# VectorE's convolution taps ahead of its gate products, chunk 0's odd jobs on other engines, and GpSimd's long operations in two halves

## The chip, the cores and the metric

One Trainium2 chip; the program runs on all 8 of its cores, which don't talk to each other. The engines of a core are TensorE (PE, with its weight loads PEld), VectorE (DVE), ScalarE (ACT), GpSimd (POOL) and the DMA queue of SyncE (SP). The metric is the time of the slowest core in microseconds, as the median of several runs.

## What is computed

One inference step of a two-layer decoder. The part around the change is the recurrent branch of layer 0 over 2048 tokens:

```python
hn = rmsnorm(x, norm_g[l])
u, g_main, q_mem, g_mem = jnp.split(hn @ w_in[l], ...)      # projection
uc, cbuf = causal_conv(u, conv0[l], conv_w[l], conv_b[l])   # 4 taps
r = sigmoid(block_diag(uc, wa) + ba); i = sigmoid(block_diag(uc, wx) + bx)
log_a = -LRU_C * r * softplus(-lam); a = exp(log_a)
h = associative_scan(a, sqrt(-expm1(2 * log_a)) * (i * uc)) # recurrence
```

Behind it come attention over 256 memory rows, the gates and the output projection of layer 0, and layer 1 with a sliding-window attention in place of the recurrence; then the final norm.

## The kernel before

Every core holds a window of the prompt that ends at its own 256 tokens, and runs the recurrence over it in 5 chunks (4 of 416 columns, a last one of 388). Channels lie on partitions, in KT = 8 tiles of 128. A step n is tile i = n % 8 of chunk c = n // 8; there are STEPS = 40 steps, and LAST = 32 is the first of the last chunk. Each fp32 product is made of three passes in a rounded format: a high part, which ACT copies (L776 and L792 `w_hi`, L769 `x_hi`), and a low part, which is raw minus high, mostly by POOL (helper L1450, for `w_lo`, `x_lo` and all later `z_lo`, `mn_lo`). Weights of the input projection are first multiplied by the norm's gain, by DVE (L1054) for items 0 to 5 and by POOL (L1458) for items 6 and 7. In chunk 0 this work is done once, next to the projection, 8 items in all; later chunks reuse the 8 pairs.

What one step n does, engine by engine, in program order:

- PE: `project(n)`, 24 products (L468) that wait for tap 3 of tile n - 3; in chunk 0 for `w_lo` of item n, at the first tile of a chunk for the parts of `x_lo` as they are read. Then `gate_products(n - 2)` (L520), which wait for tap 3 of that tile and for `q2` of tile n - 4. At i = 6 the sum over partitions of the next chunk's squares (L527), which waits for POOL's tree.
- ACT: `gate_functions(n - 2)` (L808 to L815), `first_tap(n)` (L822), in chunk 0 `w_hi` of item n + 3, at i = 3, 4 the next chunk's `x_hi`, at every fourth step the square roots (L828) between two loads of its function table.
- DVE: `u_out(n)` (L1128, the projection times the row's norm), `input_gate` and `one_less_square` of tile n - 3 (L1152 `m`, L1158 `q`; the second waits for POOL's `a` of that tile), in chunk 0 the gain of item n + 3 and at n = 4 the sign of the sinks (L1378, L1379), then taps 1 to 3 of tile n - 1 (L1145), then the scan of tile n - 10 (L1168). At i = 5 it makes a quarter of the next chunk's `x_lo` (L1064), at i = 7 and 0 the reciprocals (L1081).
- POOL: the carry of a scan (L1544), `drop` (L1525), the scan's input (L1531 `m`), the square of a (L1513 `a`, tile n - 2), in chunk 0 `w_lo` of item n + 3 and two gains, at i = 1, 2 the next chunk's squares (L1479), at i = 3 their sums by pairs (L1486), at i = 4 the tree's top (L1491, L1492), at i = 4, 5, 6 three quarters of `x_lo`.

Each engine runs its list in order and waits on semaphores.

Of the kernel before, what the change touches and what calls it, by code (L numbers as in the profile page):

```python
# [22 lines left out]
CONV_W = 4  # L23
# [25 lines left out]
WARM_UP = 30  # L49
GAIN_U_BY_POOL = (6, 7)  # L50
AHEAD = 4
# [78 lines left out]
class Mem:  # L130


    def __init__(self, nc, ctx):
# [14 lines left out]
        self.kw, self.vw = F("kw", [128, W]), F("vw", [128, W])  # L148
        eps = F("eps", [128, 2])
        self.eps, self.spare = eps[:, 0:1], eps[:, 1:2]  # L150
        self.ah0 = F("a_h0", [128, 1])
# [113 lines left out]
def build(nc, A, outs):  # L265
    with ExitStack() as ctx:
# [9 lines left out]
        w_ld = [sem(f"w{s}_ld") for s in range(SLOTS)]  # L276
        cache_ld = sem("cache_ld")

# [5 lines left out]

        wu_g, wu_g_pool, wu_hi, wu_lo0, wu_lo, x_hi, x_lo0, x_lo = (sem(n) for n in "wu_g wu_g_pool wu_hi wu_lo0 wu_lo x_hi x_lo0 x_lo".split())
        u_done, u_ev, conv0, conv, uc_ready, g_done, act_own, act_done, a2_ready, m1_ready, q2_ready, root_done, b_ready, scan_done, carried = (
# [469 lines left out]
        def act_program(act):  # L756
# [14 lines left out]
            def input_weights(i):  # L771
                if i in GAIN_U_BY_POOL:
                    act.wait_ge(wu_g_pool, i - 5)
                else:
                    act.wait_ge(wu_g, i + 1)
                f(m.w_hi[i][:, :, :], m.w_raw[i][:, :, :], ACT.Copy).then_inc(wu_hi, 1)  # L776
# [185 lines left out]
            rms(1, m.rs[0][:, :])  # L962
            input_weights(2)

            for n in range(STEPS + 2):
# [5 lines left out]
                if n < STEPS:  # L971
                    first_tap(n)
                if n < 5:
                    input_weights(n + 3)
                if n == LAST + 2:
# [72 lines left out]
        def dve_program(v):  # L1048
# [316 lines left out]
            for n in range(END):  # L1365
                c, i = divmod(n, KT)
                if i == 0 and 0 < c <= NPRE:
                    inverse_part(c, 1)
                if n < STEPS:
                    u_out(n)  # L1370
                if BEHIND <= n < STEPS + BEHIND:
                    input_gate(n - BEHIND)
                    one_less_square(n - BEHIND)
                if n == STEPS + 2:
                    inverse(SS_MEM, m.rm[:, :])
                if n == 4:
                    v.wait_ge(sink_ld, 32)
                    nc.vector.tensor_scalar(m.nsink_bc[:, :], m.nsink_bc[:, :], -1.0, None, ALU.mult)  # L1378
                    nc.vector.tensor_scalar(m.nsink8[:, :], m.nsink8[:, :], -1.0, None, ALU.mult)  # L1379
                if n < 3:  # L1380
                    gain(n + 3)
                if 1 <= n <= STEPS:
                    for k in range(1, CONV_W):
                        conv_tap(n - 1, k)
                for s in scan_at(n):
                    scan(s)
                if n >= STEPS:
                    query(n - STEPS)
                if n == STEPS + 2:
                    memory_low()  # L1390
                if c < NPRE and i == 7:
                    inverse_part(c + 1, 0)
                if c < NPRE and i == 5:
                    v.wait_ge(x_hi, 2 * c + 4)
                    b, e, w = (c + 1) % 2, slice(KT - 2, KT), xwidth(c + 1)
                    low(m.x_lo[b][:, e, 0:w], m.x_raw[b][:, e, 0:w], m.x_hi[b][:, e, 0:w], x_lo0)
                stream_gain(n - (STEPS - AHEAD - 1))
                weights(n - (STEPS - AHEAD + 1))
# [47 lines left out]
        def pool_program(g):  # L1446
            tt, own = nc.gpsimd.tensor_tensor, Chain(g, sem("pool_chain"))

            def low(dst, raw, hi, done):
                tt(dst, raw, hi.bitcast(F32), ALU.subtract).then_inc(done, 1)  # L1450

            def input_weights(i):
                g.wait_ge(wu_hi, i + 1)
                low(m.w_lo[i][:, :, :], m.w_raw[i][:, :, :], m.w_hi[i][:, :, :], wu_lo)

            def gain(i):
                w_loaded(g, i)
                tt(m.w_raw[i][:, :, :], m.w_raw[i][:, :, :], bc(m.prm[:, :, R_G], 128), ALU.mult).then_inc(wu_g_pool, 1)  # L1458

# [13 lines left out]
            def squares(c, h):  # L1473
# [4 lines left out]
                for e in (slice(4 * h, 4 * h + 2), slice(4 * h + 2, 4 * h + 4)):  # L1478
                    last = tt(m.sq[:, e, 0:n], m.x_raw[c % 2][:, e, 0:n], m.x_raw[c % 2][:, e, 0:n], ALU.mult)  # L1479
                last.then_inc(sq_done, 1)  # L1480

            def square_pairs(c, h):
                n, k = xwidth(c), 4 * h
                x = m.sq[:, :, 0:n]
                g.wait_ge(sq_done, 2 * c + h + 1)
                tt(x[:, k:k + 2, :], x[:, k:k + 2, :], x[:, k + 2:k + 4, :], ALU.add).then_inc(tree, 1)  # L1486

# [109 lines left out]
            for n in range(END):  # L1597
# [7 lines left out]
                if 2 <= n < STEPS + 2:  # L1605
                    a_square(n - 2)
                if n < 5:
                    input_weights(n + 3)
                if n in (1, 2):
                    gain(n + 5)  # L1610
                if n in (LAST + 3, LAST + 4):
# [179 lines left out]
```

## Time and profile before

| | us |
|---|---|
| median of 3 runs | 661.64 (660.83 to 661.93) |
| the profiled execution, as timed | 660.27 |
| its span on the slowest core, core 0 | 658.5 |
| PE busy | 602.3 (91%) |
| DVE busy | 441.4 (67%) |
| ACT busy | 410.9 (62%) |
| POOL busy | 469.9 (71%) |
| mean granted TensorE clock, core 0 | 0.962 of full |

Read the busy shares first, then the clock by slices, then where PE stands idle and on whom it waits. A duration in a row of DVE or POOL may hold time in which the instruction had been started but had no access yet to what it reads: the same form then shows two lengths.

### The profile page before, as it was taken

Reading aid. Unit: us, or ns where it says so; the run is one execution under the profiler, and the core shown is the slowest. Engines: PE = TensorE matmul, PEld = TensorE weight load, DVE = VectorE, ACT = ScalarE, POOL = GpSimd, SP = SyncE. Lnnn points to the kernel's source line nnn. Section 1 sums busy time; section 2 is a strip of 40 time slices with the busy share of each in tenths; the row PEclk is TensorE's granted clock in tenths of the full one; section 3 lists DMA queues with packets and bytes.
Section 4 is the critical chain, followed back from the end, with each engine's and each line's share of the span. In section 5 each row is a group of like instructions: output and inputs, shape, how many; then the busy total and the mean of one; then the engine's idle time right before and its main releaser. Section 6 shows DMA issues by size and latency. Waiting matters only on the chain.

```text
span 658.5 us, 10102 instructions; the slowest of 8 cores (655.4 to 658.5 us)
## 1 busy us (share of the span) xinstructions
PE 602.3 (91%) x3804; PEld 535.7 (81%) x3804; DVE 441.4 (67%) x678; ACT 410.9 (62%) x700; POOL 469.9 (71%) x368
## 2 busy tenths in 40 slices
PE   9896999899899899793999998999899998998993
PEld 7785887787678688593999988999899997887893
DVE  6557778998998999887467675210941567999113
ACT  4485979779779799972366464342555534767520
POOL 1799578879878739999633678779499734464692
PEclk9897999899999999798899998999989988999998
DMA  8800200200200232132453242435645531222301
GB/s 232 277 1 0 106 1 0 106 1 0 99 1 0 97 97 98 62 129 96 161 196 125 92 169 92 167 129 186 196 158 185 162 125 65 97 87 75 115 14 65
DMA packets 19152, 66.96 MB, mean 102 GB/s; under 512 B 2464, under 2 KB 4384, under 8 KB 18720
## 3 DMA queue, kind: packets, MB, share of 16 engines
q1 hardware_dynamic: 19104, 66.32, 30.2%
q8 instruction: 30, 0.49, 0.3%
q14 instruction: 18, 0.15, 0.1%
HBM read 62.86 MB, written 3.46 MB: 101 GB/s over the span
## 4 chain that ended last, share of the span: by engine, by line
PE 38%; DVE 20%; POOL 16%; ACT 14%; issue 9%; DMA 2%; SPq 0%; DVEq 0%; ACTq 0%; POOLq 0%
PE bank L551 13%; PE bank L698 12%; PE bank L468 7%; POOL w_lo L1450 3%; DVE uc L1145 3%; DVE tg L1214 2%; POOL m L1531 2%; ACT P L890 2%; PE bank L520 2%; POOL x_lo L1450 2%; ACT thr L808 2%; DMA x_raw<-in_x 2%; POOL a L1513 2%; DVE h L1168 1%; DVE kvn_raw L1176 1%
## 5 line engine op out<-in xcount | busy, mean ns | idle before, releaser
L1450 POOL TENSOR_TENSOR w_lo<-w_raw,w_hi 128x1024 fp32r<-128x1024 f32 x84 | 213.4, 2556 | 75.8 <-ACT w_hi L792 72.2
L468 PE MATMUL bank<-x_hi,w_hi 128*128 128x420 f32 (+1 forms) x312 | 116.5, 373 | 3.1 <-POOL w_lo L1450 1.7
L468 PE MATMUL bank<-x_lo,w_hi 128*128 128x420 f32 (+1 forms) x312 | 110.8, 355 | 0.0
L468 PE MATMUL bank<-x_hi,w_lo 128*128 128x420 f32 (+1 forms) x312 | 110.7, 355 | 0.0
L792 ACT ACTIVATE w_hi<-w_raw 128x1024 fp32r<-128x1024 f32 x82 | 84.8, 1050 | 32.6 <-DVE w_raw L1061 23.8
L468 PEld LDWEIGHTS bank<-x_hi,w_hi 128*128 128x128 f32 x312 | 59.7, 191 | 27.8 <-issue 22.8
L1145 DVE SCALAR_TENSOR_TENSOR uc<-bank,prm,uc 128x416 f32<-128x416 f32 (+1 forms) x120 | 77.1, 642 | 2.5
L1513 POOL TENSOR_TENSOR a<-aa 128x416 f32<-128x416 f32 (+1 forms) x40 | 44.8, 1121 | 38.6 <-ACT bank L815 38.6
L808 ACT ACTIVATE thr<-bank,dvp 64x416 f32<-64x416 f32 (+1 forms) x80 | 47.9, 599 | 34.6 <-PE bank L520 33.5
L698 PE MATMUL bank<-z_hi,w_hi 128*128 128x388 f32 (+1 forms) x192 | 61.0, 318 | 2.9 <-POOL z_lo L1450 2.8
L468 PEld LDWEIGHTS bank<-x_lo,w_hi 128*128 128x128 f32 x312 | 59.9, 192 | 1.5 <-issue 0.5
L468 PEld LDWEIGHTS bank<-x_hi,w_lo 128*128 128x128 f32 x312 | 59.6, 191 | 1.1
L698 PE MATMUL bank<-z_lo,w_hi 128*128 128x388 f32 (+1 forms) x192 | 60.5, 315 | 0.0
L698 PE MATMUL bank<-z_hi,w_lo 128*128 128x388 f32 (+1 forms) x192 | 60.2, 314 | 0.0
L551 PE MATMUL bank<-x1n_hi,w_hi 128*128 128x260 f32 x192 | 56.7, 295 | 0.0
L551 PE MATMUL bank<-x1n_lo,w_hi 128*128 128x260 f32 x192 | 55.2, 288 | 0.0
L551 PE MATMUL bank<-x1n_hi,w_lo 128*128 128x260 f32 x192 | 55.1, 287 | 0.0
L520 PE MATMUL bank<-uc,bd 64*64 64x416 f32 (+1 forms) x320 | 38.6, 554 | 17.1 <-DVE uc L1145 17.1
L551 PE MATMUL bank<-mn_hi,w_hi 128*128 128x256 f32 x128 | 39.0, 305 | 10.2 <-POOL w_lo L1450 8.6
L551 PE MATMUL bank<-x_hi,w_hi 128*128 128x388 f32 x128 | 45.3, 354 | 1.4 <-DVE tg L1204 1.4
L1531 POOL TENSOR_TENSOR m<-m,q 128x416 f32<-128x416 f32 (+1 forms) x40 | 45.8, 1146 | 0.0
L1450 POOL TENSOR_TENSOR z_lo<-zf,z_hi 128x256 fp32r<-128x256 f32 (+2 forms) x24 | 22.5, 944 | 31.4 <-ACT z_hi L909 31.2
(214 smaller groups left out, 1588.5 us busy)
## 6 DMA issues: line engine op xcount, KB each, us to landing
w_raw<-in_w SPq DMA_DIRECT2D x90, 512.0 KB, 3.5
x_raw<-in_x SPq DMA_DIRECT2D x8, 840.0 KB, 8.3
mn_raw<-in_mem_T SPq DMA_DIRECT2D x2, 1024.0 KB, 5.2
x_raw<-in_x SPq DMA_DIRECT2D x2, 784.0 KB, 6.6
x_res<-in_x_res SPq DMA_DIRECT2D x1, 1552.0 KB, 8.2
ks<-in_cache_k SPq DMA_DIRECT2D x2, 512.0 KB, 5.0
vs<-in_cache_v SPq DMA_DIRECT2D x2, 512.0 KB, 5.8
out_mem_k<-mem_kT SPq DMA_DIRECT2D x2, 512.0 KB, 3.3
```

The costliest lines, as they stand in the source:

```text
L468: last = mm(U[n % 3][:, 0:w], a[i][:, k, :], b, start=(k == 0 and q == 0), stop=(k == KT - 1 and q == 2))
L520: last = mm((GR, GI)[g][q % 2][o:o + 64, 0:w], m.bd[e, i, g, :], x[e, 0:w], start=True, stop=True)
L551: last = mm(m.bank[p % 2][:, 0:n], a[s][:, k, :], b[:, k, o:o + n], start=(k == 0 and q == 0), stop=(k == KT - 1 and q == 2))
L698: last = mm(m.bank[p % 2][:, 0:w], a[s][:, b, :], z[l][:, k, :], start=(k == 0 and q == 0), stop=(k == NI - 1 and q == 2))
L792: f(m.w_hi[j % SLOTS][:, :, :], m.w_raw[j % SLOTS][:, :, :], ACT.Copy).then_inc(w_hi, 1)
L808: last = f(thr[e, 0:w], GR[q % 2][o, 0:w], ACT.Tanh, bias=m.dvp[o, i, 2:3], scale=0.5)
L890: last = f(P[0:r, b, 0:n], src, ACT.Exp, bias=m.negm[0:r, s, b:b + 1], scale=MEM_SCALE if kind in ("m", "sm") else 1.0, accum_out=m.sums[0 ...
L1145: stt(x, u[:, k + 1:k + 1 + w], prm(i, R_CW + k), x, ALU.mult, ALU.add).then_inc(*((conv, 1) if k < 3 else (uc_ready, 1)))
L1214: stt(g, m.th[0][i % 2][:, :], 1.0, g, ALU.add, ALU.mult).then_inc(g_ready, 1)
L1450: tt(dst, raw, hi.bitcast(F32), ALU.subtract).then_inc(done, 1)
L1513: tt(m.a2[q % 3][:, 0:w], a, a, ALU.mult).then_inc(a2_ready, 1)
L1531: last = tt(b, b, m.q2[:, s % RING, 0:w], ALU.mult)
```

## The change

1. DVE's step: the gain of a weight item and the three taps now stand right behind `u_out`, ahead of `input_gate` and `one_less_square`.
2. The gains of items 6 and 7 go from POOL to DVE. A table `U_ITEMS` puts items 3 and 4 into step 0, and 5, 6, 7 into steps 1, 2, 3 on all three engines.
3. The sign of the sinks goes from DVE (step 4) to ACT (step 8).
4. ACT loads the table of Tanh by a one-column dummy before the loop.
5. POOL's `low` on three-dimensional tiles (all `w_lo`, `x_lo`, `mn_lo`), its squares and its sums by pairs are issued as two instructions of half the columns; the semaphore counts with the second.

```diff
-GAIN_U_BY_POOL = (6, 7)
+U_ITEMS = {0: (3, 4), 1: (5,), 2: (6,), 3: (7,)}
...
             input_weights(2)
+            f(m.spare2[:, 0:1], m.eps[:, 0:1], ACT.Tanh)
...
-                if n < 5:
-                    input_weights(n + 3)
+                if n == KT:
+                    act.wait_ge(sink_ld, 32)
+                    for x in (m.nsink_bc, m.nsink8):
+                        f(x[:, :], x[:, :], ACT.Copy, scale=-1.0).then_inc(sinks_turned, 1)
+                for j in U_ITEMS.get(n, ()):
+                    input_weights(j)
...
                     u_out(n)
+                if n == STEPS + 2:
+                    inverse(SS_MEM, m.rm[:, :])
+                for j in U_ITEMS.get(n, ()):
+                    gain(j)
+                if 1 <= n <= STEPS:
+                    for k in range(1, CONV_W):
+                        conv_tap(n - 1, k)
                 if BEHIND <= n < STEPS + BEHIND:
                     input_gate(n - BEHIND)
                     one_less_square(n - BEHIND)
-                if n == STEPS + 2:
-                    inverse(SS_MEM, m.rm[:, :])
-                if n == 4:
-                    v.wait_ge(sink_ld, 32)
-                    nc.vector.tensor_scalar(m.nsink_bc[:, :], m.nsink_bc[:, :], -1.0, None, ALU.mult)
-                    nc.vector.tensor_scalar(m.nsink8[:, :], m.nsink8[:, :], -1.0, None, ALU.mult)
-                if n < 3:
-                    gain(n + 3)
-                if 1 <= n <= STEPS:
-                    for k in range(1, CONV_W):
-                        conv_tap(n - 1, k)
...
+            def in_halves(dst, a, b, op):
+
+                n = dst.shape[1] // 2
+                for e in (slice(0, n), slice(n, 2 * n)):
+                    last = tt(dst[:, e, :], a[:, e, :], b[:, e, :], op)
+                return last
+
             def low(dst, raw, hi, done):
-                tt(dst, raw, hi.bitcast(F32), ALU.subtract).then_inc(done, 1)
+                if len(dst.shape) == 3:
+                    last = in_halves(dst, raw, hi.bitcast(F32), ALU.subtract)
+                else:
+                    last = tt(dst, raw, hi.bitcast(F32), ALU.subtract)
+                last.then_inc(done, 1)
...
-            def gain(i):
-                w_loaded(g, i)
-                tt(m.w_raw[i][:, :, :], m.w_raw[i][:, :, :], bc(m.prm[:, :, R_G], 128), ALU.mult).then_inc(wu_g_pool, 1)
...
-                    last = tt(m.sq[:, e, 0:n], m.x_raw[c % 2][:, e, 0:n], m.x_raw[c % 2][:, e, 0:n], ALU.mult)
+                    last = in_halves(m.sq[:, e, 0:n], m.x_raw[c % 2][:, e, 0:n], m.x_raw[c % 2][:, e, 0:n], ALU.mult)
...
-                tt(x[:, k:k + 2, :], x[:, k:k + 2, :], x[:, k + 2:k + 4, :], ALU.add).then_inc(tree, 1)
+                in_halves(x[:, k:k + 2, :], x[:, k:k + 2, :], x[:, k + 2:k + 4, :], ALU.add).then_inc(tree, 1)
...
-                if n < 5:
-                    input_weights(n + 3)
-                if n in (1, 2):
-                    gain(n + 5)
+                for j in U_ITEMS.get(n, ()):
+                    input_weights(j)
```

## Rows read from the trace of the kernel before

**Rows 1.** The page: busy time by engine, and the granted clock by slices.

```profile
PE 602.3 (91%) x3804; PEld 535.7 (81%) x3804; DVE 441.4 (67%) x678; ACT 410.9 (62%) x700; POOL 469.9 (71%) x368
...
PEclk9897999899999999798899998999989988999998
```

**Rows 2.** The chain that ended last, chunk 0: start, length, engine and line.

```profile
51.90 1.75 DVE neg_sinks L1378
53.65 1.91 DVE neg_sinks L1379
```

**Rows 3.** Timeline of PE, chunk 0: start, busy, instruction, [idle before <-releaser].

```profile
57.53 1.66 PE L520 MATMUL bank<-uc,bd 64*64 64x416 f32 x8 [5.14 <-DVE uc L1145]
...
65.99 0.97 PE L527 MATMUL bank<-sq,ones 128*128 128x420 f32 x2
```

**Rows 4.** Timeline of PE, chunks 1 to 3.

```profile
119.43 1.31 PE L520 MATMUL bank<-uc,bd 64*64 64x416 f32 x8 [2.00 <-DVE uc L1145]
...
169.04 0.93 PE L520 MATMUL bank<-uc,bd 64*64 64x416 f32 x8 [2.11 <-DVE uc L1145]
173.22 0.46 PE L468 MATMUL bank<-x_hi,w_hi 128*128 128x420 f32 x1 [0.77 <-POOL x_lo L1450]
181.64 0.93 PE L520 MATMUL bank<-uc,bd 64*64 64x416 f32 x8 [0.21 <-DVE uc L1145]
...
217.79 0.93 PE L520 MATMUL bank<-uc,bd 64*64 64x416 f32 x8 [1.54 <-DVE uc L1145]
221.74 0.45 PE L468 MATMUL bank<-x_hi,w_hi 128*128 128x392 f32 x1 [0.68 <-POOL x_lo L1450]
230.09 0.93 PE L520 MATMUL bank<-uc,bd 64*64 64x416 f32 x8 [0.57 <-DVE uc L1145]
```

**Rows 5.** Stretches: length, busy (count) of PE, PEld, DVE, ACT, POOL, clock, DMA.

```profile
57.50:61.80 4.30, 4.26 (x16) 2.85 (x17) 4.23 (x7) 2.51 (x5) 4.30 (x4) 0.50 0.00 0
...
119.40:123.40 4.00, 3.97 (x16) 2.82 (x17) 3.96 (x6) 3.87 (x6) 4.00 (x3) 0.57 0.94 366
...
149.90:173.20 23.30, 20.44 (x114) 16.45 (x110) 20.54 (x27) 22.02 (x30) 23.16 (x21) 1.00 0.20 66
```

**Rows 6.** Timeline of POOL, chunk 0 and steps 20 to 22.

```profile
22.22 8.02 POOL L1450 TENSOR_TENSOR w_lo<-w_raw,w_hi 128x1024 fp32r<-128x1024 f32 x3
33.80 2.38 POOL L1450 TENSOR_TENSOR w_lo<-w_raw,w_hi 128x1024 fp32r<-128x1024 f32 x1 [3.55 <-ACT w_hi L776]
...
62.78 1.77 POOL L1492 TENSOR_TENSOR sq<-sq 128x420 f32<-128x420 f32 x1
...
159.72 1.09 POOL L1492 TENSOR_TENSOR sq<-sq 128x420 f32<-128x420 f32 x1
...
166.38 1.98 POOL L1450 TENSOR_TENSOR x_lo<-x_raw,x_hi 128x840 fp32r<-128x840 f32 x1
...
171.18 1.99 POOL L1450 TENSOR_TENSOR x_lo<-x_raw,x_hi 128x840 fp32r<-128x840 f32 x1
```

**Rows 7.** Instructions of tile w_raw, chunk 0: count, ns min/median/max.

```profile
L1054 DVE TENSOR_TENSOR w_raw<-w_raw,prm x6: 1215/1226/2075, 10.4 to 36.0; 128x1024 f32<-128x1024 f32 x6
L1458 POOL TENSOR_TENSOR w_raw<-w_raw,prm x2: 1907/2406/2904, 36.1 to 45.3; 128x1024 f32<-128x1024 f32 x2
```

**Rows 8.** Timeline of DVE, the scans beside the two operations of rows 6.

```profile
168.90 1.64 DVE L1168 TENSOR_TENSOR_SCAN h<-aa,carry,m 128x416 f32<-128x416 f32 x1
...
173.87 1.48 DVE L1168 TENSOR_TENSOR_SCAN h<-aa,carry,m 128x416 f32<-128x416 f32 x1
```

**Rows 9.** Timelines behind the chunks: PE twice, POOL, DVE.

```profile
312.50 0.55 PE L551 MATMUL bank<-mn_hi,w_hi 128*128 128x256 f32 x1 [8.62 <-POOL w_lo L1450]
...
553.40 2.08 PE L605 MATMUL bank<-kT,qf 64*128 64x256 f32 x8 [2.33 <-ACT P L890]
...
578.53 2.36 POOL L1450 TENSOR_TENSOR w_lo<-w_raw,w_hi 128x1024 fp32r<-128x1024 f32 x1 [0.21 <-ACT w_hi L792]
...
578.56 2.35 DVE L1254 TENSOR_TENSOR row_stats<-row_stats,neg_sinks 128x4 f32<-128x4 f32 x1
```

More of the change, by code:

```diff
@@ L148, in __init__ @@
         self.kw, self.vw = F("kw", [128, W]), F("vw", [128, W])
-        eps = F("eps", [128, 2])
-        self.eps, self.spare = eps[:, 0:1], eps[:, 1:2]
+        eps = F("eps", [128, 3])
+        self.eps, self.spare, self.spare2 = eps[:, 0:1], eps[:, 1:2], eps[:, 2:3]
         self.ah0 = F("a_h0", [128, 1])
@@ L276, in build @@
         w_ld = [sem(f"w{s}_ld") for s in range(SLOTS)]
-        cache_ld = sem("cache_ld")
+        cache_ld, sinks_turned = sem("cache_ld"), sem("sinks_turned")
         st_mem, st_out, st_y = sem("mem_stored"), sem("states_stored"), sem("y_stored")
@@ L283, in build @@
         sq_done, mem_tree, tree, tree_top, ss_done, rt_done, r_ready = (sem(n) for n in "sq_done mem_tree tree tree_top ss_done rt_done r_ready".split())
-        wu_g, wu_g_pool, wu_hi, wu_lo0, wu_lo, x_hi, x_lo0, x_lo = (sem(n) for n in "wu_g wu_g_pool wu_hi wu_lo0 wu_lo x_hi x_lo0 x_lo".split())
+        wu_g, wu_hi, wu_lo0, wu_lo, x_hi, x_lo0, x_lo = (sem(n) for n in "wu_g wu_hi wu_lo0 wu_lo x_hi x_lo0 x_lo".split())
         u_done, u_ev, conv0, conv, uc_ready, g_done, act_own, act_done, a2_ready, m1_ready, q2_ready, root_done, b_ready, scan_done, carried = (
@@ L771, in input_weights @@
             def input_weights(i):
[L772 to L775, printed above, removed]
+                act.wait_ge(wu_g, i + 1)
                 f(m.w_hi[i][:, :, :], m.w_raw[i][:, :, :], ACT.Copy).then_inc(wu_hi, 1)
@@ L1431, in dve_program @@
             nc.vector.tensor_copy(m.kw[:, W - 1:W], m.kT[:, NF - 1:NF]).then_inc(kw_new, 1)
+            v.wait_ge(sinks_turned, 2)
             for i in range(KT):
```

## The prediction

> **What bounds the kernel now.** I read the page first: PE is busy 91% of the span, the others 62 to 71%, and the granted clock has dips [rows 1]. So time can go only where PE idles, where its clock falls after idling, or where a chain sets its start. Next the timeline of PE for its idle gaps, the chain for what stands ahead of them, the stretches for the clock, and then the timelines of POOL and DVE side by side, since both are what PE waits for.
>
> Chunk 0 has one large gap, 5.14 us ahead of a gate product, released by a tap [rows 3]. Ahead of that tap the chain has the two sign flips of the sinks, 1.75 and 1.91 us for 16 and 2 columns [rows 2]. For 4.3 us after the gap PE runs at the lower of its two levels, 0.50 of 2.4 GHz [rows 5]. Chunks 1 to 3 have the same pattern each: a gap of 2.00, 2.11 or 1.54 us ahead of a gate product, in two of them 0.77 and 0.68 us more in the projection that follows, released by POOL's `x_lo`, and 0.21 and 0.57 us at the end [rows 4]. So behind the tap that seems to bind, POOL is nearly as late.
>
> Third reading: how POOL and DVE disturb each other. A DVE gain takes 1.22 us, once 2.08 [rows 7]; that one began while POOL did the first of three queued `w_lo`. The three took 8.02 us, where one alone takes 2.38 [rows 6]: 1.0 us more than 3 x 2.34. I read it so: a DVE instruction that reads two operands from SBUF waits for POOL's current one, goes in ahead of the next that POOL has queued, and POOL then loses DVE's whole duration. The work on this shared path adds up. Halving POOL's instructions shortens DVE's wait and saves POOL nothing; a gain moved from POOL to DVE still costs POOL about 1.1 us (1.22 less overlap), not 0.
>
> **The change part by part.** *Halves.* A POOL operation of 420 columns takes 1.09 us, one of 840 takes 1.98 [rows 6]. Each starts some 0.05 before its predecessor's end, so two halves cost 2 x 1.04 against 1.94: 0.14 us per halved operation. Bounds: 0 and 0.20 (2 x 1.09 - 1.98). I take 0.14 for all.
>
> *Chunk 0, POOL.* POOL is busy without a break from 33.80 to the tree's end at 62.78 + 1.77 = 64.55, after 3.55 us idle on a `w_hi` [rows 6]. Removed: two gains, 1.91 + 2.90 = 4.8 [rows 7] (the 2.90 holds 0.95 lost to DVE). The idle time is used, since items 3 and 4 are offered in step 0: 3.55. Added: 7 `w_lo`, 4 squares, 2 sums and 2 early `x_lo` halved, 15 x 0.14 = 2.1; five gains on DVE that each now fall inside POOL's busy time, 5 x 1.05 less the 1.0 already there, 4.2. Net 4.8 + 3.55 - 2.1 - 4.2 = 2.0, so the tree ends at 62.6. The first `w_lo` that PE needs comes later (DVE's gain goes between its halves, 1.1, and the halves ahead add 0.3 to 0.5), but PE has that much room later in the chunk.
>
> *Chunk 0, PE.* With the taps ahead of the wait on POOL's `a`, and both sign flips gone, the 5.14 us gap goes. What is late next is the sum over partitions, which waits for the tree: 62.8 in place of 65.99 [rows 3], a gain of 3.2. PE, which would get there near 61, has a new gap of about 2 us there, and after a gap of 2.00 us PE ran 3.4 us at half clock (0.57 over 4.0 us, [rows 5]). That costs 1.7 at most; I take 1.5 for each new dip. Chunk 0: -3.2 + 1.5 = -1.7, from -7 (all of the gap and 2 us of slow clock go) to 0.
>
> *Chunks 1 to 3, the stretch of POOL.* From 149.90 to 173.20 POOL is busy for 23.16 of 23.30 us [rows 5], from the square `a` that ACT releases to the last `x_lo` that PE reads, for which it waits until 173.22 [rows 4]. Five halved operations lie in it, 2 sums and 3 `x_lo`: +0.7. And one more scan: before, the taps stood between `q` and the scan, so scans began at 168.90 and 173.87, after the `x_lo` of 166.38 (1.98 us) and 171.18 (1.99 us) had ended [rows 6, 8]. With the taps first, the scan follows `q` at once, 0.6 us behind POOL's `a`, and gets in between the halves of `x_lo`. The last of them, which used to run behind the stretch, is now inside: +0.75, from what such an entry cost before (L1492 at 62.78 took 1.77 us, 0.7 above its like, [rows 6]); from 0 to 0.9. The taps' 2.0 us leave the path to the gate product, but PE then only reaches the third pair of `x_lo` sooner and waits there. Per chunk +1.45, three times 4.35, less the gaps at 181.64 and 230.09 that a less delayed DVE closes, 0.21 + 0.57: +3.6. From -3 (DVE's relief reaches PE) to +6.
>
> *Chunks 1 to 3, the clock.* The two gaps of a chunk (2.11 + 0.77, 1.54 + 0.68) become one, of 3 to 4 us. Chunks 2 and 3 show 9 in every slice, where chunk 1's start shows 8 [rows 1], and the stretch above ran at 1.00 [rows 5]. The gaps of 5.14, 8.62 and 2.33 us [rows 3, 9] all lie in or next to slices of 8 or less [rows 1]. Chunk 1 pays already. +1.5 for each of two chunks: +3.0, from 0 to 4.5.
>
> *280 to 312.* POOL bounds again and ends with a `w_lo` for which PE waits 8.62 us [rows 9]; four operations in it are halved: +0.6, from 0 to 1.5.
>
> *Behind.* `w_lo` is halved everywhere. DVE's tiny operations of layer 1's attention wait for it, as the one at 578.56, 2.35 us beside a `w_lo` of 2.36 [rows 9]. Halves cut such a wait by 1.1. Six of them lie on the chain, but PE idles there only 2.33 us before 553.40 and less at four places behind: I take -3.0, from -5 to +0.5.
>
> *At nothing.* ACT's Tanh table comes into idle time ahead of its first tap; the two sinks copies at step 8 fall between PE-bound gate functions, and if that cover is gone cost 0.4. DVE's new wait for them stands in layer 1, hundreds of us later.
>
> Sum: -1.7 + 3.6 + 3.0 + 0.6 - 3.0 = +2.5 on the profiled 660.27 us, 662.8. That execution lies 1.4 below the median of the runs, 661.64, so the forecast is 664.1.
>
> One rule is weighed here. Rows 6 and 7 show a waiting DVE instruction going ahead of a queued POOL one. The Trainium skill (SBUF — State Buffer, Who interferes with whom) says that a DVE instruction with two SBUF inputs contends with a GpSimd instruction that reads SBUF, and that "issue order, not op shape, decides who blocks". By that rule a half that POOL queued before DVE came would go first, and the sum would be that of rival 3; the trace speaks against it in the one place shown.
>
> **The rivals.** *1, DVE sets the stretches, not POOL.* The case on the other side. DVE's waits halve (a scan takes 1.64 us for some 1.0 of work, [rows 8]), taps and `q` come earlier, POOL's extra falls into its idle time, and no new dip comes. Chunk 0 gives its full 7.1 (5.14 and 2 of slow clock), chunks 1 to 3 nothing, the part behind 3.0: -10.1, 651.5. It decides from the point where a stretch of POOL is 23.3 us or shorter. For it: DVE is what the profile names in six of eight gaps [rows 3, 4]. Against it: POOL's unbroken stretch and the 0.77 and 0.68 us on `x_lo`.
>
> *2, the clock stays up.* Gaps merge as said but no dip follows: 3.0 + 1.5 fewer, -2.0, 659.6. For it: 2.11 and 0.77 us within 5 us left the clock at 1.00.
>
> *3, halves bring DVE nothing.* POOL's queued half goes first. Then no scan joins the stretch (3 x 0.75 fewer), and the part behind gives 0: +3.2, 664.9.
>
> *4, longer dips.* The dip after the 5.14 us gap lasted 4.3 us beyond it [rows 5], 2.1 us of PE's time; as much after each of four gaps, chunk 1's too, is 4 x 0.6 and a second slice lost once: +3, 667.
>
> **How the numbers follow.** Forecast 0.42, rival 1 0.24, rival 2 0.20, rival 3 0.06, rival 4 0.08. A measurement of this kernel can tell 0.2%, 1.3 us, from no change. Slower than 662.9: 0.30 of the forecast's 0.42, rivals 3 and 4, together 0.43. Faster than 660.3: rival 1, 0.12 of rival 2, 0.02 of the forecast: 0.38. Same: 0.19. The range reaches to both: 650 to 669; the forecast's own is 661 to 668.
>
> **What would show it.** Right: the gap at 57.53 gone and one before the sum over partitions near 63; in chunks 1 to 3 one gap of 3 to 4 us released by `x_lo`, with a dip behind it; scans between the halves of `x_lo`; the time from the `a` after ACT to the last `x_lo` some 24.6 us in place of 23.2. Wrong: a stretch no longer than before, the clock at 1.00 through all chunks, or PE's gaps on `x_lo` under 1 us. The forecast also falls if PE's lateness at the first `w_lo` isn't made up in chunk 0, or if the gain in layer 1 is far from 3.

## The result, and the profile after

| | before | after |
|---|---|---|
| median of 6 runs, us | 661.42 (659.99 to 661.93) | 663.77 (663.52 to 663.96) |
| ratio | | 1.0039, 95% interval 1.0026 to 1.0051 |
| span of the profiled execution, slowest core, us | 658.5 | 661.8 |
| PE busy, us | 602.3 | 604.2 |
| DVE busy, us | 441.4 | 428.4 |
| POOL busy, us | 469.9 | 489.7 |

The change makes the kernel 0.4% slower; the forecast was 664.1. The total agrees better than its terms do, and the sections below are about the terms. Every ratio is of fast runs alone, without those in which a die shows a lower granted clock; two medians given with the experiments, 656.04 and 650.48, hold such slow runs and would be 0.2 lower without them. In the code after, lines stand a few places elsewhere: the projection is L469, the gate products L521, POOL's halves L1453, the scan L1171.

The page after: busy time by engine, and the granted clock by slices (as [rows 1]).

```profile
PE 604.2 (91%) x3804; PEld 537.2 (81%) x3804; DVE 428.4 (65%) x678; ACT 411.4 (62%) x703; POOL 489.7 (74%) x494
...
PEclk9998999799899999799799999999989998999998
```

The timeline of PE after, core 7, its idle gaps (as [rows 3, 4, 9]).

```profile
59.37 0.93 PE L521 MATMUL bank<-uc,bd 64*64 64x416 f32 x8 [1.96 <-DVE q L1161]
...
62.39 1.77 PE L528 MATMUL bank<-sq,ones 128*128 128x420 f32 x2 [2.09 <-POOL sq L1499]
...
124.14 0.72 PE L469 MATMUL bank<-x_hi,w_hi 128*128 128x420 f32 x1 [3.50 <-POOL x_lo L1453]
...
177.16 0.46 PE L469 MATMUL bank<-x_hi,w_hi 128*128 128x420 f32 x1 [3.50 <-POOL x_lo L1453]
...
228.18 0.45 PE L469 MATMUL bank<-x_hi,w_hi 128*128 128x392 f32 x1 [3.46 <-POOL x_lo L1453]
...
321.69 0.55 PE L552 MATMUL bank<-mn_hi,w_hi 128*128 128x256 f32 x1 [8.77 <-POOL w_lo L1453]
```

The 5.14 us gap of chunk 0 is gone, and the sum over partitions comes at 62.39 with a gap of 2.09 us before it. Chunks 1 to 3 have one gap of 3.5 us each, released by `x_lo`. That is the pattern that was forecast, but for one gap more: 1.96 us ahead of a gate product at 59.37.

Stretches of the kernel after, columns as in [rows 5]: behind the gaps at 62.39, 124.14, 177.16 and 228.18.

```profile
62.00:70.00 8.00, 7.61 (x23) 6.62 (x24) 2.86 (x5) 6.29 (x8) 8.00 (x11) 0.59 0.00 0
123.00:131.00 8.00, 6.86 (x24) 4.96 (x25) 5.02 (x7) 0.92 (x3) 4.52 (x8) 0.57 0.21 84
177.00:182.00 5.00, 4.83 (x20) 3.53 (x20) 2.61 (x4) 0.00 (x0) 3.55 (x8) 0.66 0.15 58
228.00:233.00 5.00, 4.82 (x21) 3.51 (x21) 2.91 (x6) 0.00 (x0) 3.58 (x8) 0.66 0.00 0
```

Each of these four gaps comes with a dip to the lower level of the clock. With a mean of 0.59 over 8 us the first lasts 2 x 0.41 x 8 = 6.6 us in this stretch and has begun a little ahead of it; in stretches of 0.5 us it goes from 61.8 to 68.6 and the second from 123.2 to 130.0, 6.8 us each. The other two last 2 x 0.34 x 5 = 3.4.

The dips are not the same on every core, and the time is that of the slowest. In this execution all 8 cores have a dip at each of the three gaps of 3.5 us. At the first it is 6.8 us on six cores and 3.4 on two. Around the sum over partitions, with 2.09 or 2.10 us of idle time ahead of it everywhere, it is 6.8 us on the four cores (0, 2, 6, 7) whose gap ahead of the gate product is 1.95 or 1.96 us. On the four where that gap is 0.51 to 0.53 us it is 3.4 us three times, and on core 3 there is none. A stretch of core 3:

```profile
56.00:70.00 14.00, 11.38 (x64) 8.93 (x62) 8.46 (x13) 10.80 (x16) 13.92 (x16) 1.00 0.02 3
```

To compare runs, the rest of the text uses intervals between five kinds of points on PE: P, the start of the second tile's projection near 24; S1 to S4, the sums over partitions of chunks 0 to 3 (L527); SM, the sum for the memory's rows, from the same line; M, the wait of 6 to 9 us on `w_lo` near 312; and the end. In us, each from the timeline of PE of the slowest core:

| | P to S1 | S1 to S2 | S2 to S3 | S3 to S4 | S4 to SM | SM to M | M to end |
|---|---|---|---|---|---|---|---|
| before | 41.4 | 45.9 | 49.5 | 49.4 | 51.3 | 50.5 | 346.0 |
| after | 37.4 | 49.0 | 53.0 | 51.5 | 53.6 | 52.2 | 340.1 |
| taps first alone | 42.0 | 48.7 | 50.5 | 50.4 | 50.8 | 50.2 | 346.6 |
| halves alone | 49.6 | 45.9 | 51.3 | 50.0 | 51.9 | 51.5 | 341.2 |
| after, POOL whole | 35.7 | 47.4 | 50.5 | 50.4 | 50.8 | 50.2 | 346.7 |
| after, taps last | 37.2 | 47.5 | 50.0 | 50.0 | 51.9 | 51.6 | 339.3 |
| moves alone | 35.7 | 46.4 | 49.5 | 49.4 | 51.2 | 50.7 | 346.2 |
| moves, halves behind | 36.6 | 46.4 | 49.3 | 49.6 | 51.3 | 51.4 | 340.3 |
| after, `x_lo` whole | 37.4 | 49.0 | 50.7 | 50.4 | 51.1 | 51.7 | 341.4 |
| after, filled gaps | 37.5 | 51.7 | 50.6 | 50.3 | 52.5 | 51.8 | 342.1 |

The change loses 8.9 us between P and M (3.9 gained up to S1, 12.8 lost behind it) and regains 5.9 behind M.

### The profile page after: what moved, and what is told of

Its sections match the earlier page's. It is cut to its first block, busy times and chain, and to the rows that moved or that the text cites. A ratio compares the mean times of both kernels' runs of the same rounds, so it can differ in the third digit from the quotient of the medians.

```text
span 661.8 us, 10231 instructions; the slowest of 8 cores (659.5 to 661.8 us)
## 1 busy us (share of the span) xinstructions
PE 604.2 (91%) x3804; PEld 537.2 (81%) x3804; DVE 428.4 (65%) x678; ACT 411.4 (62%) x703; POOL 489.7 (74%) x494
## 4 chain that ended last, share of the span: by engine, by line
PE 46%; POOL 25%; DVE 11%; ACT 11%; issue 5%; DMA 2%; SPq 0%; DVEq 0%; ACTq 0%; POOLq 0%
PE bank L552 16%; PE bank L699 12%; PE bank L469 9%; POOL w_lo L1453 7%; POOL x_lo L1453 4%; POOL sq L1453 4%; POOL m L1538 2%; PE bank L521 2%; POOL a L1520 2%; DMA x_raw<-in_x 2%; ACT P L888 1%; DVE kvn_raw L1179 1%; POOL z_lo L1460 1%; ACT thr L806 1%; POOL sq L1498 1%
## 5 line engine op out<-in xcount | busy, mean ns | idle before, releaser
L1453 POOL TENSOR_TENSOR w_lo<-w_raw,w_hi 128x512 fp32r<-128x512 f32 x168 | 232.4, 1414 | 61.4 <-ACT w_hi L790 61.4
L469 PE MATMUL bank<-x_hi,w_hi 128*128 128x420 f32 (+1 forms) x312 | 118.1, 379 | 12.3 <-POOL x_lo L1453 10.5
L469 PE MATMUL bank<-x_hi,w_lo 128*128 128x420 f32 (+1 forms) x312 | 112.2, 360 | 0.0
L469 PE MATMUL bank<-x_lo,w_hi 128*128 128x420 f32 (+1 forms) x312 | 112.1, 359 | 0.0
L469 PEld LDWEIGHTS bank<-x_hi,w_hi 128*128 128x128 f32 x312 | 60.4, 193 | 37.7 <-issue 22.7
L1520 POOL TENSOR_TENSOR a<-aa 128x416 f32<-128x416 f32 (+1 forms) x40 | 40.7, 1019 | 53.3 <-ACT bank L813 53.3
L469 PEld LDWEIGHTS bank<-x_lo,w_hi 128*128 128x128 f32 x312 | 60.6, 194 | 1.7 <-issue 0.7
L469 PEld LDWEIGHTS bank<-x_hi,w_lo 128*128 128x128 f32 x312 | 60.6, 194 | 1.2
L1453 POOL TENSOR_TENSOR x_lo<-x_raw,x_hi 128x420 fp32r<-128x420 f32 (+1 forms) x30 | 39.8, 1349 | 12.8 <-ACT sq L765 10.4
L521 PE MATMUL bank<-uc,bd 64*64 64x416 f32 (+1 forms) x320 | 38.5, 551 | 9.2 <-DVE q L1161 9.2
L552 PE MATMUL bank<-x_lo,w_hi 128*128 128x388 f32 x128 | 44.3, 346 | 0.0
```

The source lines that it names most:

```text
L469: last = mm(U[n % 3][:, 0:w], a[i][:, k, :], b, start=(k == 0 and q == 0), stop=(k == KT - 1 and q == 2))
L521: last = mm((GR, GI)[g][q % 2][o:o + 64, 0:w], m.bd[e, i, g, :], x[e, 0:w], start=True, stop=True)
L552: last = mm(m.bank[p % 2][:, 0:n], a[s][:, k, :], b[:, k, o:o + n], start=(k == 0 and q == 0), stop=(k == KT - 1 and q == 2))
L1453: last = tt(dst[:, e, :], a[:, e, :], b[:, e, :], op)
L1520: tt(m.a2[q % 3][:, 0:w], a, a, ALU.mult).then_inc(a2_ready, 1)
```

## The experiments

### Each part of the change alone, or taken out

**Taps first alone**, in the kernel before.

```diff
+                if 1 <= n <= STEPS:
+                    for k in range(1, CONV_W):
+                        conv_tap(n - 1, k)
                 if BEHIND <= n < STEPS + BEHIND:
                     input_gate(n - BEHIND)
...
-                if 1 <= n <= STEPS:
-                    for k in range(1, CONV_W):
-                        conv_tap(n - 1, k)
```

> The kernel before with one edit: VectorE's three taps stand ahead of input_gate and one_less_square in every step. Own theory (GpSimd's stretch grows by what a VectorE instruction takes from it, and one more scan gets in): chunk 0 gives 1 to 3 us, since the sign flips still stand in step 4; chunks 1 to 3 lose 0.75 us each for the scan and up to 1.5 us each for a clock dip behind a merged gap; nothing behind. Together 0 to +4 us, the a-to-last-x_lo stretch near 24.0 us in place of 23.3. Rival 1 (VectorE sets the stretches): 3 to 7 us faster, the stretch no longer than before. Rival 2 (the clock stays up): within 1 us of the kernel before.

Ratio to before 1.0045 (1.0032 to 1.0059), 3.0 us slower. But POOL's stretch from `a` to the last `x_lo` is 23.1 us and not longer. The timelines of POOL and DVE of this kernel, steps 21 and 22:

```profile
170.20 1.98 POOL L1450 TENSOR_TENSOR x_lo<-x_raw,x_hi 128x840 fp32r<-128x840 f32 x1
172.13 0.91 POOL L1544 COPY carry<-h 128x1 f32<-128x1 f32 x1
...
175.01 1.97 POOL L1450 TENSOR_TENSOR x_lo<-x_raw,x_hi 128x840 fp32r<-128x840 f32 x1
176.93 0.92 POOL L1544 COPY carry<-h 128x1 f32<-128x1 f32 x1
```

```profile
170.77 2.30 DVE L1168 TENSOR_TENSOR_SCAN h<-aa,carry,m 128x416 f32<-128x416 f32 x1
...
176.39 1.48 DVE L1168 TENSOR_TENSOR_SCAN h<-aa,carry,m 128x416 f32<-128x416 f32 x1
```

The scan at 170.77 waits until `x_lo` ends at 172.18 and then holds up the carry behind it, which takes 0.91 us in place of 0.18. The scan at 176.39 does the same, behind the last `x_lo`. So the loss is not a longer stretch. The largest part of it lies where a gain of 1 to 3 us was expected: P to S1 is not shorter (42.0 for 41.4), with a gap of 3.65 us ahead of the sum over partitions, and S1 to S2, behind a dip of 6.8 us, is 2.8 us longer. In chunks 1 and 2 it is 1.0 us each. PE's 2.11 and 0.77 us [rows 4] have become one gap of 2.63, less in sum, but with a dip of 3.4 us behind it. Before, only chunk 1 had a dip [rows 5], and that one lay ahead of the wait on `x_lo`, which took it up: chunk 1 with it is as long as chunk 2 without (49.5 and 49.4 us). A dip behind `x_lo` has no such wait after it to hide in.

**Halves alone**, in the kernel before.

```diff
...
             def low(dst, raw, hi, done):
-                tt(dst, raw, hi.bitcast(F32), ALU.subtract).then_inc(done, 1)
+                if len(dst.shape) == 3:
+                    last = in_halves(dst, raw, hi.bitcast(F32), ALU.subtract)
+                else:
+                    last = tt(dst, raw, hi.bitcast(F32), ALU.subtract)
+                last.then_inc(done, 1)
...
-                    last = tt(m.sq[:, e, 0:n], m.x_raw[c % 2][:, e, 0:n], m.x_raw[c % 2][:, e, 0:n], ALU.mult)
+                    last = in_halves(m.sq[:, e, 0:n], m.x_raw[c % 2][:, e, 0:n], m.x_raw[c % 2][:, e, 0:n], ALU.mult)
```

The sums by pairs are halved too.

> The kernel before with one edit: all of GpSimd's three-dimensional low parts, squares and sums by pairs in two halves. Own theory: 0.14 us per halved operation on GpSimd's path, so +0.7 us in each of chunks 1 to 3, +0.6 at the memory's w_lo, chunk 0 within 1.5 us, and 3 to 6 us less behind it where VectorE's small operations wait half as long: 1 to 3 us faster in all. Rival 1: 3 to 6 us faster and chunks 1 to 3 not longer. Rival 3 (the queued half goes first): 3 us slower, nothing gained behind.

Ratio 1.0082 (1.0069 to 1.0095), 5.4 us slower: a miss. The stretch (23.85 in place of 23.2 us) and the part behind M (4.8 us shorter) are as expected. S2 to S3 is 1.8 us longer in place of 0.7, with a dip of 6.8 us where there were 3.4 before, and chunk 0 loses 8.2. Its gap ahead of the gate products has grown from 5.14 to 13.62 us. The timelines of PE, DVE and POOL of this kernel:

```profile
64.88 1.67 PE L520 MATMUL bank<-uc,bd 64*64 64x416 f32 x8 [13.62 <-DVE uc L1145]
```

```profile
51.53 6.05 DVE L1378 TENSOR_SCALAR neg_sinks<-neg_sinks 128x16 f32<-128x16 f32 x1
57.50 5.40 DVE L1379 TENSOR_SCALAR neg_sinks<-neg_sinks 8x2 f32<-8x2 f32 x1
```

```profile
50.96 2.49 POOL L1453 TENSOR_TENSOR w_lo<-w_raw,w_hi 128x512 fp32r<-128x512 f32 x2
53.41 4.14 POOL L1453 TENSOR_TENSOR sq<-sq 128x420 f32<-128x420 f32 x4
57.51 0.19 POOL L1536 TENSOR_TENSOR aa<-aa,keep 128x1 f32<-128x1 f32 x1
57.65 0.88 POOL L1524 TENSOR_TENSOR a<-aa 128x416 f32<-128x416 f32 x1
58.49 2.48 POOL L1453 TENSOR_TENSOR w_lo<-w_raw,w_hi 128x512 fp32r<-128x512 f32 x2
60.93 1.95 POOL L1502 TENSOR_TENSOR sq<-sq 128x840 f32<-128x840 f32 x1
```

A flip of 16 columns that took 1.75 us before takes 6.05, another of 2 columns 5.40. The first lets five POOL instructions begin after it has been started, the second as many; each ends where a row of POOL ends (57.55, 62.88). A waiting DVE instruction did not go ahead of the next queued one here.

**The change with POOL's operations whole.**

```diff
-                if len(dst.shape) == 3:
-                    last = in_halves(dst, raw, hi.bitcast(F32), ALU.subtract)
-                else:
-                    last = tt(dst, raw, hi.bitcast(F32), ALU.subtract)
-                last.then_inc(done, 1)
+                tt(dst, raw, hi.bitcast(F32), ALU.subtract).then_inc(done, 1)
```

Its squares and sums by pairs are whole too.

> The changed kernel with GpSimd's operations whole again, the rest of the change kept. Own theory: the chunks give back 0.7 us each and the memory's w_lo 0.6, the part behind loses the 5.9 us that the changed kernel made up there: 2 to 4 us slower than the changed kernel, 666 to 668 us. If the part behind doesn't come from the halves (for instance only from where the clock dips happen to fall), this kernel is 1 to 3 us faster than the changed one. Scans still join the stretch from a to the last x_lo, now behind a whole x_lo: near 24.0 us.

Median 657.10 us, ratio 0.9946 (0.9934 to 0.9958), 6.7 us faster than the changed kernel where 2 to 4 slower was expected. The loss behind M is about as large as expected (346.7 for 340.1), but between P and M the halves cost 11.7 us (296.7 for 285.1), not some 3. The stretch is 23.1 us, where 24.0 was expected, and the gap on `x_lo` in chunk 1 is 2.62 or 2.63 us on every core. It has a dip behind it on core 5, the slowest, and none on core 0, of which this is a stretch:

```profile
114.00:124.00 10.00, 7.38 (x41) 5.99 (x41) 9.82 (x14) 6.91 (x13) 7.54 (x11) 1.00 0.30 122
```

**The change with the taps last.**

```diff
                 for j in U_ITEMS.get(n, ()):
                     gain(j)
+                if BEHIND <= n < STEPS + BEHIND:
+                    input_gate(n - BEHIND)
+                    one_less_square(n - BEHIND)
                 if 1 <= n <= STEPS:
                     for k in range(1, CONV_W):
                         conv_tap(n - 1, k)
-                if BEHIND <= n < STEPS + BEHIND:
-                    input_gate(n - BEHIND)
-                    one_less_square(n - BEHIND)
```

> The changed kernel with VectorE's old order in its step (input_gate and one_less_square, then the gain, then the taps), the rest of the change kept. Own theory: the scan falls out of the stretch and the gaps of chunks 1 to 3 split again, so the stretch is near 24.0 us and the two extra clock dips go; chunk 0 keeps most of its gain since the sign flips are gone; the part behind stays: 655 to 659 us, 5 to 8 us faster than the changed kernel. Rival 1: slower than the changed kernel by 3 us or more, with a gap of 3 us or more ahead of chunk 0's gate products.

The gain stays ahead of `input_gate`, where the change put it, and not between it and the taps as the expectation says; both stand in one step only at step 3.

Median 655.59, ratio 0.9918 (0.9906 to 0.9930), 8.2 us faster than the changed kernel, as expected. The stretch is 23.85 us, and the gaps are split again (2.41 and 1.03 in chunk 1).

**The moves alone**: that kernel with POOL's operations whole, so that of the change only chunk 0's odd jobs (and the gain's place) are left.

> The changed kernel with VectorE's old order and with GpSimd's operations whole: of the change only chunk 0's odd jobs elsewhere. If each part's price adds up (taps first 0.9 us for each of three chunks as shown by the run with the taps alone, halves 6 us gained behind and the rest lost in the chunks): 655 to 658 us, about 4 us faster than the kernel before, all of it ahead of chunk 1, and equal to the kernel before from there on. If the moves only pay together with the halves or the taps (rival): within 1.5 us of the kernel before.

Median 656.04, ratio 0.9915 (0.9877 to 0.9954). P to S1 is 5.7 us shorter than before, the rest within 0.5 us per interval, as expected. The three parts don't add: taps +3.0, halves +5.4 and moves -5.6 make +2.8, near the +2.6 of all three, but only because two interactions cancel. With the moves in, halves cost nothing in all (656.04 to 655.59): the flips that they would hold up are gone, and what they still cost up to M (288.1 for 282.8 us) they bring back behind it (339.3 for 346.2). With moves and halves in, the taps cost 8.2 instead of 3.0.

### The two flips

**Only the flips moved to ACT**, in the kernel before.

```diff
+                if n == KT:
+                    act.wait_ge(sink_ld, 32)
+                    for x in (m.nsink_bc, m.nsink8):
+                        f(x[:, :], x[:, :], ACT.Copy, scale=-1.0).then_inc(sinks_turned, 1)
...
-                if n == 4:
-                    v.wait_ge(sink_ld, 32)
-                    nc.vector.tensor_scalar(m.nsink_bc[:, :], m.nsink_bc[:, :], -1.0, None, ALU.mult)
-                    nc.vector.tensor_scalar(m.nsink8[:, :], m.nsink8[:, :], -1.0, None, ALU.mult)
...
+            v.wait_ge(sinks_turned, 2)
```

> The kernel before with one edit: the two sign flips of the sinks go from VectorE in step 4 to ScalarE in step 8. Theory from the trace of the run with halves alone, where the two flips took 6.05 and 5.40 us: a one-input instruction of VectorE gets in only at some boundaries of GpSimd's list, so the flips are what the moves save: 3 to 4 us faster, with the gap ahead of the gate products of chunk 0 down from 5.14 us to under 2. Rival: POOL's a is as late in any case, then the gap stays above 3.5 us and the time within 1 us.

Ratio 1.0033 (0.9992 to 1.0073), profiled span 659.0 us for 658.5: nothing gained, a miss. The timeline of PE of this kernel says why:

```profile
53.47 0.93 PE L520 MATMUL bank<-uc,bd 64*64 64x416 f32 x8 [1.50 <-DVE uc L1149]
...
60.67 0.93 PE L520 MATMUL bank<-uc,bd 64*64 64x416 f32 x8 [1.48 <-DVE uc L1149]
...
64.19 1.77 PE L527 MATMUL bank<-sq,ones 128*128 128x420 f32 x2 [2.59 <-POOL sq L1493]
```

The gap of 5.14 us is now three, 5.57 in sum. POOL was nearly as late as the flips, and what the chain of waits named was only the last of two. P to S1 is 1.3 us shorter, but the dip now stands behind S1, and S1 to S2 is 2.4 us longer (48.3 for 45.9).

**Halves, with the flips on ACT**: both edits in the kernel before.

> The kernel before with two edits: GpSimd's operations in halves, and the two sign flips on ScalarE. If the 13.62 us gap of the run with halves alone comes from the flips, it goes here and chunk 0 is 8 to 10 us shorter than there: 655 to 658 us. The part behind is the same 6 us shorter than before as there. If it comes from the halves on GpSimd's own path, the gap stays over 5 us and the time over 660 us.

Ratio 0.9967 (0.9938 to 0.9995), by the ratios 7.6 us faster than halves alone; P to S1 is 41.6 us in place of 49.6, as expected, and no gap of chunk 0 exceeds 2.71 us. So the 13.62 us gap came from the flips and not from POOL's own path. The median, 660.69, is above the 655 to 658 that were expected: S1 to S2, behind a dip of 6.8 us, is 1.9 us longer.

**Halves, flips as two-input instructions** on DVE.

```diff
-                    nc.vector.tensor_scalar(m.nsink_bc[:, :], m.nsink_bc[:, :], -1.0, None, ALU.mult)
+                    stt(m.nsink_bc[:, :], m.nsink_bc[:, :], -2.0, m.nsink_bc[:, :], ALU.mult, ALU.add)
...
```

The second flip is written the same way.

> The kernel before with halves, and with the two sign flips still on VectorE in step 4, but written as a two-input instruction (-2 times x plus x) in place of a one-input one. In the run with halves alone the one-input flips took 6.05 and 5.40 us, past five starts of GpSimd instructions each, while every two-input instruction passed at most one. If the number of inputs decides: each flip takes under 1.5 us, the 13.62 us gap shrinks to 3 to 5 us, and the time is 5 to 9 us below that run's 666.5, near 659. If not (rival: it's the place in the order or luck): the flips take over 4 us again and the time stays over 664.

Ratio 1.0087 (1.0062 to 1.0112). The timeline of DVE:

```profile
52.53 6.05 DVE L1378 SCALAR_TENSOR_TENSOR neg_sinks<-neg_sinks 128x16 f32<-128x16 f32 x1
58.50 5.38 DVE L1379 SCALAR_TENSOR_TENSOR neg_sinks<-neg_sinks 8x2 f32<-8x2 f32 x1
```

The same lengths as with one input: the theory of the inputs falls. What lets a scan enter at the first boundary and a flip only at the sixth stays open.

### The stretch and the clock

**The change with only `x_lo` whole.**

```diff
-                low(m.x_lo[b][:, e, 0:n], m.x_raw[b][:, e, 0:n], m.x_hi[b][:, e, 0:n], x_lo)
+                tt(m.x_lo[b][:, e, 0:n], m.x_raw[b][:, e, 0:n], m.x_hi[b][:, e, 0:n].bitcast(F32), ALU.subtract).then_inc(x_lo, 1)
```

> The changed kernel with only the x_lo parts whole again (w_lo, squares and sums by pairs stay in halves). If the scan reaches the stretch only through the boundary between the halves of the last x_lo: the stretch from a to the last x_lo is 23.2 to 23.5 us in place of 24.49, the gaps there 2.7 us in place of 3.5, and the time 4 to 7 us below the changed kernel. If the halves cost by their number alone (0.13 us each): stretch 24.1, 1 to 2 us faster.

Ratio 0.9928 (0.9902 to 0.9954), 657.83 us, 5.9 below the changed kernel (7.3 by the ratios). The stretch is 23.3 to 23.4 us and the gaps 2.61 and 2.62 in chunks 1 and 2. In the changed kernel, timelines of POOL and DVE:

```profile
169.32 2.88 POOL L1453 TENSOR_TENSOR x_lo<-x_raw,x_hi 128x420 fp32r<-128x420 f32 x2
172.14 0.18 POOL L1551 COPY carry<-h 128x1 f32<-128x1 f32 x1
...
174.30 2.81 POOL L1453 TENSOR_TENSOR x_lo<-x_raw,x_hi 128x420 fp32r<-128x420 f32 x2
177.06 0.18 POOL L1551 COPY carry<-h 128x1 f32<-128x1 f32 x1
```

```profile
169.91 1.39 DVE L1171 TENSOR_TENSOR_SCAN h<-aa,carry,m 128x416 f32<-128x416 f32 x1
...
174.87 1.38 DVE L1171 TENSOR_TENSOR_SCAN h<-aa,carry,m 128x416 f32<-128x416 f32 x1
```

Against the rows with whole `x_lo` above: two halves with a scan between them take 2.81, one whole takes 1.97, and the carry behind it 0.18 in place of 0.92. The scan's 0.73 us is paid either way; the boundary in the last `x_lo` moves it from behind PE's release to ahead of it. That and 5 x 0.13 for the halves is the longer stretch: 24.5 us for the 23.1 with the taps first alone.

**The change with filled gaps**: 18 products of ones at the third pair of `x_lo`, never read.

```diff
                     elif i == 0 and k % 2 == 0:
+                        if k == 4:
+                            pe.wait_ge(rt_done, ss_of_chunk(c))
+                            for _ in range(18):
+                                mm(SS[:, 0:128], m.ones[:, :], m.ones[:, :], start=True, stop=True)
                         pe.wait_ge(x_lo, 3 * c + k // 2 + 1)
```

> The changed kernel with 18 extra products of 128x128 ones at the third pair of x_lo of chunks 1 to 4, where PE waits 3.50 us; they take about 2.8 us of that gap and their result is never read. GpSimd's stretch stays 24.5 us and the gap shrinks to about 0.7 us. If the clock falls because PE idles 3.5 us there, the dips behind the four x_lo points go and it is 4 to 7 us faster than the changed kernel (each dip of 3.4 us costs up to 1.7). If the dips cost nothing because the next wait takes them up, or come from something else: within 1 us of it.

Ratio 0.9991 (0.9964 to 1.0019); against the changed kernel's 1.0039 that is 3.2 us faster (2.0 by the medians), less than expected. Stretches of this kernel behind the gaps of chunks 1 to 3:

```profile
124.00:132.00 8.00, 8.00 (x53) 6.97 (x53) 6.78 (x10) 3.30 (x6) 4.78 (x8) 1.00 0.01 4
175.00:180.00 5.00, 5.00 (x36) 4.02 (x35) 3.87 (x5) 0.30 (x1) 4.38 (x8) 1.00 0.03 8
225.00:230.00 5.00, 5.00 (x36) 4.09 (x35) 3.81 (x7) 1.17 (x3) 4.15 (x8) 1.00 0.06 18
```

The clock stays at full and POOL's stretch is the same 24.5 us, so the dips came from PE's idling. S2 to SM is 4.9 us shorter than in the changed kernel (153.3 for 158.2), although the filler took 4.18 us and ended 0.5 us behind `x_lo`. It also runs at 71.17, at the first tile of chunk 1, where PE had no gap on `x_lo` to fill, and S1 to S2 is 2.7 us longer.

### The part behind, and a faster kernel

**Moves, and halves only for the `w_lo` made from gate phase 0 on**; taps last, all else whole.

```diff
-                    low(m.w_lo[s][:, :, :], m.w_raw[s][:, :, :], m.w_hi[s][:, :, :], w_lo)
+                    lo, raw, hi = m.w_lo[s], m.w_raw[s], m.w_hi[s].bitcast(F32)
+                    for e in (slice(0, 4), slice(4, 8)) if j >= J_G0 + AHEAD else (slice(0, 8),):
+                        last = tt(lo[:, e, :], raw[:, e, :], hi[:, e, :], ALU.subtract)
+                    last.then_inc(w_lo, 1)
```

> Candidate to beat both: chunk 0's moves, VectorE's old order, and halves only for the w_lo that GpSimd makes from gate phase 0 on (behind the last place where PE waits for one). By the shares so far: the kernel with the moves alone less the 5 to 7 us that halves gain behind: 649 to 653 us. If the gain behind isn't from those w_lo but from halved x_lo or from where the clock falls, it equals the kernel with the moves alone within 1.5 us.

Median 650.48 us, ratio 0.9807 (0.9756 to 0.9858), faster than both kernels by more than 10 us. M to end is 340.3 us for 346.2 in the kernel with the moves alone. So the halves of `w_lo` make the whole gain behind.

**The same in quarters.**

> The kernel with chunk 0's moves and halved w_lo from gate phase 0 on (650.5 us), with those w_lo in four quarters instead. If VectorE's wait for GpSimd's current instruction is what the halves cut, quarters cut it once more by half (up to 0.6 us each time), and the part behind gives 1 to 3 us more: 647.5 to 650 us. Rival: the added instructions on GpSimd (0.28 us per w_lo) or the more frequent entries of VectorE make its w_lo late, then the gaps on w_lo and z_lo grow and it is 1 to 5 us slower.

Median 655.96, ratio 0.9898 (0.9859 to 0.9938), 5.5 us slower than with halves. M to end is 346.7 us for 340.3, so the whole gain behind is lost again. The timelines of DVE, POOL and PE of this kernel, layer 1:

```profile
509.35 5.95 DVE L1237 TENSOR_SCALAR row_stats<-row_stats 1x4 f32<-1x4 f32 x1
```

```profile
504.85 10.43 POOL L1462 TENSOR_TENSOR w_lo<-w_raw,w_hi 128x256 fp32r<-128x256 f32 x15
```

```profile
516.16 0.59 PE L552 MATMUL bank<-x1n_hi,w_hi 128*128 128x260 f32 x1 [3.97 <-DVE q_rot L1350]
```

The rival, and in a form that nobody had named: POOL works through its quarters of 0.7 us without a pause, a DVE instruction of 4 elements waits 5.95 us while the last eight of the 15 shown begin, and PE stands for 3.97 us behind it. It is what befell the flips. With the clock's dip of 6.8 us around that gap, the part from 471 to the end makes 5.2 of the 6.4 us.

## Why the prediction came out right, and where its steps did not

**Chunk 0**, forecast -3.2 + 1.5 = -1.7. The gap went, POOL's tree came next, and S1 came 3.9 us earlier after P than before. The dip behind it was mis-sized: S1 to S2 is 3.1 us longer, so chunk 0 is only 0.8 us faster. Priced at 1.5, it lasted 6.8 us, of which some 6.2 stand behind the gap and cost half their length, 3.1. With whole operations it lasts 3.4, and S1 to S2 is 47.4 us; but it also lasts 3.4 with filled gaps, in a kernel with the same halves that is the changed one up to there, and on three of the changed kernel's own cores. What goes with the 6.8 us is the gap of 1.96 ahead of a gate product, which was not forecast (0.98 with filled gaps, 0.23 with whole operations); no run changes it by itself. The first `w_lo` came no later (24.95 for 24.63): its first half had ended before the gain was started.

**The stretch**, forecast +1.45 per chunk, 24.6 us. It measured 1.3 and 24.5 us. The halves were 0.13 us each for a forecast 0.14, the scan 0.73 for 0.75. The reason given for the scan held too: it "gets in between the halves of `x_lo`". It takes both parts of the change, which my expectation of the taps alone had missed: with whole operations the scan follows `q` and doesn't get in, and with halves alone it comes too late.

**The clock**, forecast +3.0 for two dips, in chunks 2 and 3. Filling the gaps gave back 4.9 us at least. "Chunk 1 pays already" is the step that failed: its dip before was hidden ahead of the wait on `x_lo`, and the one after is 6.8 us long, of which 5.9 stand behind it (S2 to S3 53.0 us, with the gap filled 50.6). From S2 to SM the change lost 8.0 us (158.2 for 150.2), where steps two and three together had 6.6. The dips of 6.8 us in chunks 0 and 1 are rival 4's mechanism at two of its four gaps. Rival 2 is out: on all 8 cores each of the three gaps of 3.5 us had a dip, where before 2.11 and 0.77, and 1.54 and 0.68 us [rows 4] had none on any core. For gaps of 2 to 2.7 us the length doesn't settle it: 2.00 us had a dip on all 8 cores before, and 2.63 us had one on core 5 of the kernel with whole operations and none (2.62 us) on core 0.

**280 to 312**, forecast +0.6. SM to M lost 1.7 us. POOL's own path there, from its `a` at 289.32 (280.66 before) to M, grew by 0.5 us, as forecast. With halves alone the interval loses 1.0, and the rest appears only together with the taps first. The gap at 277 is 5.39 us, 4.66 before, and the dip around it 10.2 us, where it was 6.8 before and also 6.8 with halves alone, behind the same 5.39 us; no run changes this dip by itself, so how much of the rest it makes is not shown.

**Behind**, forecast -3.0, measured -5.9. The step that failed is its scope. I counted DVE's tiny operations of layer 1, and there it was right (from 477.4 and 484.2 to the end, 181.1 us before and 177.6 after). I left out layer 0's gates. Instructions of tile `tg`, before and after: count, ns min/median/max.

```profile
L1214 DVE SCALAR_TENSOR_TENSOR tg<-th,tg x12: 555/1552/2443, 338.8 to 401.8; 128x388 f32<-128x388 f32 x12
```

```profile
L1217 DVE SCALAR_TENSOR_TENSOR tg<-th,tg x12: 555/1260/1448, 347.0 to 408.2; 128x388 f32<-128x388 f32 x12
```

The gate's product waited for a whole `w_lo` as well. From M to the output projection PE was busy for 83.79 of 85.30 us before and for 82.18 of 82.30 after. So 1.4 us of the 3.0 gained there is idle time that is gone. The other 1.6 is busy time: the dip at M is 10.2 us long before and 6.8 after. With halves alone it stays 10.2, and that part takes 82.9 us.

So the total is right by luck, by two misses that cancel: up to M, in the times of the two traces, the change cost 9.2 us for a forecast 5.5, and behind M it brought 5.9 for 3.0. (The three chances that the prediction adds up for a slower kernel, 0.30, 0.06 and 0.08, make 0.44 where it has 0.43.) **Rival 1** is out: the stretch grew, and DVE, 13 us less busy, brought nothing to the chunks. **Rival 3** is out for the scans, which entered between the halves, and for the part behind, which gained; but its mechanism is real elsewhere, and it deserved more than its 0.06. The Trainium skill (SBUF — State Buffer, Who interferes with whom) says that issue order decides who blocks. Taken as the prediction took it, with a half that POOL has queued counted as issued, the scans speak against it and the flips and the 4-element instruction speak for it. Taken by the starts in the trace, it is the other way round: a scan started ahead of the next half and got in, while the flips had started ahead of five POOL instructions each (6.05 and 5.40 us) and were passed by all of them. The trace agrees with either reading in some places only, and my own rule, that a waiting DVE instruction goes next, fails at the flips.

## What to carry to other kernels

Split the operations of the engine that blocks only where the blocked engine is what everyone waits for; where the blocker itself sets the pace, each split costs its fixed time and opens a door in the path. Before moving an instruction that the chain names, look for the second-latest: removing it alone brought nothing here, moving it together with POOL's gains and the order of the items 5.6 us. And count a merged gap at its length plus the part of the clock's dip that stands behind it, which here cost up to about 3 us (S1 to S2, 49.0 for 45.9).

## What the runs showed of the hardware that I had not expected

- Short DVE instructions can be starved by back-to-back short POOL instructions: 6.05 and 5.40 us for 16 and 2 columns, 5.95 us for 4 elements, where such short ones behind a whole operation of 2.4 us took 2.40 us at most. For the flips it is no matter of one or two inputs.
- A scan that waits cost POOL 0.73 us wherever it entered here, even if the next POOL instruction is a copy of one column (0.91 us for 0.18).
- Equal gaps didn't get equal dips. In one execution, a gap of 0.5 and then one of 2.1 us had 3.4 us at the lower clock on three cores and none on a fourth, and with whole operations a gap of 2.62 or 2.63 us had 3.4 us on one core and none on another.
